# Retention stage: prefix state update moved ahead of a projection, and own-tile loads moved behind prefix-tile loads

**Profiler page.** How to read it: one execution, slowest core, us unless ns; L and a number is a source line. 1 busy time by engine, 2 the same in 40 slices (tenths; PEclk the granted TensorE clock), 3 DMA queues, 4 the chain that set the end, 5 groups by cost and what they waited for, 6 DMA issues and landing times.

```text
span 2147.7 us, 32589 instructions; the slowest of 8 cores (2127.3 to 2147.7 us)
## 1 busy us (share of the span) xinstructions
PE 1834.3 (85%) x11901; PEld 1011.0 (47%) x12000; DVE 887.6 (41%) x1706; ACT 449.0 (21%) x1063; POOL 274.4 (13%) x267
## 2 busy tenths in 40 slices
PE   1789333167999998979999999999999999999997
PEld 1456222133444444434455555555455545545653
DVE  6488888852545454432534112211311231131127
ACT  3454321121434343320320000000000000000014
POOL 3002000000212121110100210121012002101100
PEclk9899555589999999989999999999999999999999
DMA  9652002715747475445655895397287729828604
GB/s 214 154 166 96 1 1 35 120 37 160 112 100 112 100 112 122 82 130 134 60 89 49 119 114 82 51 146 99 20 118 101 96 38 144 113 20 113 64 10 168
DMA packets 307500, 204.23 MB, mean 95 GB/s; under 512 B 219152, under 2 KB 278416, under 8 KB 303632
## 3 DMA queue, kind: packets, MB, share of 16 engines
q0 software_dynamic: 258688, 104.87, 42.0%
q1 hardware_dynamic: 48656, 97.28, 14.5%
HBM read 279.16 MB, written 27.82 MB: 143 GB/s over the span
## 4 chain that ended last, share of the span: by engine, by line
PE 54%; issue 0%; ACT 0%; DVE 0%; DVEq 0%; ACTq 0%
PE ps L1346 32%; PE ps L1370 16%; PE ps L1323 6%; PE ps L238 0%; PE ps L1359 0%; DVE actT L1411 0%; ACT sil L1461 0%; ACT sqs L1468 0%; DVEq L1268 0%; ACT mixT L270 0%; ACT small L1475 0%; DVE small L1434 0%; DVE small L1437 0%; DVEq L1410 0%; ACTq L1460 0%
## 5 line engine op out<-in xcount | busy, mean ns | idle before, releaser
L1346 PE MATMUL ps<-mixT,wgu 128*128 128x384 bf16 x4224 | 689.0, 326 | 1.5 <-ACT mixT L270 1.3
L1346 PEld LDWEIGHTS ps<-mixT,wgu 128*128 128x128 bf16 x4224 | 413.1, 98 | 275.9 <-issue 1.8
L1370 PE MATMUL ps<-w,actT 128*128 128x512 bf16 x1551 | 340.1, 379 | 12.3 <-DVE actT L1411 10.9
L1411 DVE TENSOR_TENSOR actT<-sil,ps 128x384 bf16<-128x384 f32 x132 | 73.2, 555 | 598.1 <-ACT sil L1461 598.1
L1380 DVE TENSOR_TENSOR xn<-xn,ps 128x512 f32<-128x512 f32 x252 | 171.9, 687 | 260.9 <-PE ps L1370 177.0
L1461 ACT ACTIVATE sil<-ps 128x384 f32<-128x384 f32 x132 | 64.8, 491 | 908.2 <-PE ps L1346 908.2
L1370 PEld LDWEIGHTS ps<-w,actT 128*128 128x128 bf16 x1584 | 154.6, 98 | 197.3 <-issue 11.8
L1297 POOL DMA_DIRECT2D wgu<-w_f x88 | 101.2, 1155 | 596.7 <-PE ps L1346 533.0
L997 PE MATMUL ps<-wkv,hTp 128*128 128x512 bf16 x499 | 117.5, 389 | 27.1 <-DMA hTp<-hT_d 13.7
L352 PE MATMUL ps<-ring,wblk 128*128 128x384 bf16 (+1 forms) x768 | 126.3, 326 | 13.9 <-DMA wblk<-w_in 10.6
L393 PE MATMUL ps<-uT,Wop 32*128 32x144 bf16 (+1 forms) x1024 | 30.4, 302 | 123.0 <-ACT wzs L499 74.1
(11 more groups left out here) (208 smaller groups left out, 1576.2 us busy)
## 6 DMA issues: line engine op xcount, KB each, us to landing
wgu<-w_f POOLq DMA_DIRECT2D x88, 512.0 KB, 8.6
w<-w_f POOLq DMA_DIRECT2D x11, 2048.0 KB, 17.3
xa<-xs SPq DMA_DIRECT2D x17, 1024.0 KB, 8.9
hTp<-hT_d SPq DMA_DIRECT2D x32, 512.0 KB, 5.2
xn<-xs SPq DMA_DIRECT2D x9, 1024.0 KB, 7.7
y<-yo SPq DMA_DIRECT2D x18, 512.0 KB, 2.8
hT_d<-ring SPq DMA_DIRECT2D x17, 512.0 KB, 9.5
wqg<-w_in POOLq DMA_DIRECT2D x8, 1024.0 KB, 10.0
```

What stands on the lines that cost most here:

```text
L1346: ins = pe.matmul(ps[pb + x][:, 0:cn], wgu[fc % 3][:, k, x, :], h2T[:, k, c0:c0 + cn], start=(k == 0), stop=(k == 15))
L1370: ins = pe.matmul(ps[4 + cb][:], actT[k][:, ri * 128:(ri + 1) * 128], w2[:, k, cb * 512:(cb + 1) * 512], start=(k == 0), stop=(k == G - 1))
L1411: v.tensor_tensor(out=actT[fi][:, c0:c0 + cn], in0=sil[n % 2][:], in1=ps[(n % 2) * 2 + 1][:, 0:cn], op=ALU.mult).then_inc(s_act, 1)
```

**Starting point.**

- time of the profiled execution: 2149.26 us
- span of its slowest core (core 6): 2147.7 us
- spans of the 8 cores: 2127.3 to 2147.7 us
- median of 3 runs (lowest, highest): 2245.47 us (2146.85, 2305.69)
- TensorE (PE) matmul busy: 1834.3 us, 85%
- VectorE (DVE), ScalarE (ACT), GpSimd (POOL) busy: 887.6, 449.0, 274.4 us
- projections of prefix tiles, `kv_proj` on `hTp`: 117.5 us busy, 27.1 us idle ahead of them
- projections of own tiles, `kv_proj` on `hTo`: 129.2 us busy, 5.3 us idle ahead of them
- mean granted TensorE clock, core 6: 0.941

**Reference program.**

```python
h = rms_norm(x, norm_mix)
u, q, k, v, g = split(h @ w_in)          # D_MODEL 2048, 8 heads of 128
qh, kh, vh = rotary(heads(q), pos), rotary(heads(k), pos) * 128 ** -0.5, heads(v)

def step(r, inp):                        # one chunk of 128 tokens
    qc, kc, vc = inp
    scores = einsum('bhnd,bhmd->bhnm', qc, kc) * mask
    o = einsum('bhnm,bhme->bhne', scores, vc) + einsum('bhnd,bhde->bhne', qc, r) * q_decay
    r_new = r * chunk_decay + einsum('bhmd,bhme->bhde', kc * k_decay, vc)
    return r_new, o
...
x = x + concatenate([s5_out, silu(g) * groupnorm(o)]) @ w_out
```

**Modification.**

`kv_state`, the two matmuls of the state update with their waits, is made a function. For prefix tiles it is called at the head of an iteration, ahead of the projection two tiles further on; for own tiles it stays where it was. The three loads of own tiles, each of three tiles, were the first that SyncE issued in the stage; now each stands behind the load of a prefix tile, that of tile 4, 5 and 6 of the first pass. What is computed and what is loaded stay the same.

```diff
--- before.py
+++ after.py
@@ -913,15 +913,16 @@
         with nc.Block(no_gpsimd_drain=True) as block:
             @block.sync
             def _(sp):
-                for i in range(3):
-                    sp.dma_start(out=hTo[:, 3 * i:3 * i + 3], in_=hT_d[8 + 3 * i:11 + 3 * i].rearrange("t p k c -> p t k c")
-                                 ).then_inc(s_hTo[i], 16)
                 for n in range(4, NTIL):
                     hp, t = tile(n)
                     c = hp * 8 + t
                     if t < 8 and c >= 4:
                         sp.wait_ge(p_kvp, (c - 4) // 8 * NT + (c - 4) % 8 + 1)
                         sp.dma_start(out=hTp[c % 4][:], in_=hT_d[t]).then_inc(s_hTp[c % 4], 16)
+                    if n < 7:
+                        i = n - 4
+                        sp.dma_start(out=hTo[:, 3 * i:3 * i + 3], in_=hT_d[8 + 3 * i:11 + 3 * i].rearrange(
+                            "t p k c -> p t k c")).then_inc(s_hTo[i], 16)
                     sp.wait_ge(d_k, n - 3)
                     if real(n - 4):
                         sp.wait_ge(d_q, rth(n - 4) + 1)
@@ -1012,11 +1013,28 @@
                     if half:
                         ins.then_inc(p_qg, 1)
 
+                def kv_state(p):
+                    t = p % NT
+                    pe.wait_ge(d_k, p + 1)
+                    pe.wait_ge(a_v, p + 1)
+                    if real(p):
+                        pe.wait_ge(a_R, rth(p) + 1)
+                    elif t == 0 and p:
+                        pe.wait_ge(a_R, rth(p))
+                    for x in range(2):
+                        X = slice(x * 128, (x + 1) * 128)
+                        ins = pe.matmul(ps[7][:, X], kh[p % 2][:, X], vh[p % 2][:, X], start=(t == 0 and x == 0),
+                                        stop=(t == 15), skip_group_check=True)
+                    ins.then_inc(p_kv, 1)
+
                 pe.wait_ge(g_qm, 2)
                 kv_proj(0)
                 for n in range(NTIL + 2):
                     p, o = n - 1, n - 2
                     ahead = lead(n)
+                    early = 0 <= p < NTIL and p % NT < 8
+                    if early:
+                        kv_state(p)
                     if ahead:
                         kv_proj(ahead[0])
                     if real(p):
@@ -1056,19 +1074,8 @@
                         ins.then_inc(p_rot, 1)
                     if real(n):
                         qg_proj(n, 1)
-                    if 0 <= p < NTIL and p % NT < 16:
-                        t = p % NT
-                        pe.wait_ge(d_k, p + 1)
-                        pe.wait_ge(a_v, p + 1)
-                        if real(p):
-                            pe.wait_ge(a_R, m + 1)
-                        elif t == 0 and p:
-                            pe.wait_ge(a_R, rth(p))
-                        for x in range(2):
-                            X = slice(x * 128, (x + 1) * 128)
-                            ins = pe.matmul(ps[7][:, X], kh[p % 2][:, X], vh[p % 2][:, X], start=(t == 0 and x == 0),
-                                            stop=(t == 15), skip_group_check=True)
-                        ins.then_inc(p_kv, 1)
+                    if 0 <= p < NTIL and p % NT < 16 and not early:
+                        kv_state(p)
                     if real(p):
                         pe.wait_ge(d_sT, m + 1)
                         if m:
```

**Forecast.** The prediction took TensorE, busy for 85% of the span, to bound the kernel. Steps 12.5 us, less 1 in the last pass, plus 3 in the first, gave about 15 us, from 2149 to 2134 us, range 2120 to 2148.

**Outcome.** The kernel now needs 0.71% less time.

The changed kernel took 2132.59 us (median of 15 runs), the kernel before 2152.59 us. The ratio is 0.9929, with a 95% interval from 0.9913 to 0.9946. Of 2149 us that is 15.3 us less, 11.6 to 18.7 with the interval. Forecast were 2134 us and 15 us less.

What follows compares the result with a forecast made beforehand.

Steps and rivals of the forecast that it cites:

- some 17 steps at 0.75 us: Prefix steps of all passes: each step that loses the wait for the copy of v gains 0.75 us, 12 to 13 us.
- one at the head of each of passes 2 to 4 was expected to stay: First wait for the copy of v in passes 2 to 4 stays, as ScalarE still finishes the previous pass's last tile.
- the wait of 10.0 us ahead of tile 4: First pass: most of this 10 us wait comes back as waits ahead of tiles 6 and 7.
- 3 us for the moved loads: First pass: 3 us of gain remain beyond the steps already counted.
- the landing of tile 7: First pass: tile 7 arrives at about 521 to 525 us in the trace, behind 6.5 MB taking some 31 us.
- 5 us of gain from the slowest core: First pass: the projection of tile 7, which ran at 529.01 us, starts only some 5 us earlier.
- 1 us for a longer wait for a prefix tile: Last pass: about 1 us of the step gain turns into a longer wait for a prefix tile.
- the stages behind keep what is gained: Stages after retention: bound by TensorE, they keep the whole gain of about 15 us.

**Why the prediction was right, and where its terms were off.**

**The main cause.** The retention stage makes four passes, and in each of them TensorE projects eight prefix tiles and then its own tiles. The change gained 15.3 us (ratio 0.9929) because the state update of a prefix tile no longer holds up the copy of v of the tile two further on. That copy needs the buffer that the update reads, and the projection after next needs the copy. Before, update, copy and projection ran one behind the other once per prefix tile, 0.90 us from the start of the update to that of the projection; after, 0.11 us. With the new order alone and the loads left where they were, the ratio was 0.9929 as well. With the old order and a third buffer for v it was 0.9928. Two different ways out of one circle gave one time, and the circle is the cause. The timeline of before shows it in three rows, here in the second pass:

```profile
635.47 0.27 PE L1069 MATMUL ps<-vh,kh 128*128 128x128 bf16 x2
635.84 0.38 ACT L1112 ACTIVATE vh<-ps 128x256 bf16<-128x256 f32 x1 [3.45 <-PE ps L1069]
...
636.37 3.61 PE L997 MATMUL ps<-wkv,hTp 128*128 128x512 bf16 x16 [0.63 <-ACT vh L1112]
```

ScalarE had been idle for 3.45 us ahead of a copy of 0.38 us, and what released it was TensorE's own small matmul. An engine that waits for a helper which waits for the engine itself is what to look for.

**The price of a step.** Forecast were some 17 steps at 0.75 us, 12.5 us. There were 21 waits for the copy, and one at the head of each of passes 2 to 4 was expected to stay, and did, so that the count was 18. A step fell from 4.35 to 3.56 us, by 0.79. The three waits that are left, 3.8 us together, grew from about 1.0 to 1.3 us each; ScalarE then still finishes the last tile of the pass before. Passes 2 and 3 so lost 3.6 and 3.5 us (45.2 to 41.7 and 41.8 us from the first projection to that of tile 9, mean of the 8 cores). This term was right in its mechanism and, at that rate for four passes, some 2 us too small.

**The first pass.** The forecast was right in kind: the wait of 10.0 us ahead of tile 4 came back as shorter ones, though ahead of tiles 5 to 7 and not of 6 and 7 alone, since reordering takes no bytes out of the queue. It was wrong in size. It counted 3 us for the moved loads beyond the steps without waits. The whole pass gained 4.0 us in the traces, and passes 2 and 3 gained 3.6 us by the steps alone, so some 0.4 us was left for the loads. With the order alone it took 43.0 us, with the whole change 42.3 us, and the two kernels had the same ratio, though to 3 or 4 us only.

The traces show where the moved loads lose again what they save. The load of tile 4 must wait until the projection of tile 0 has freed its buffer, and now every own-tile load stands behind it. The first load went out 3.7 us after the pass's first projection, and not 0.5 us ahead of it (means of the cores), and tile 7 landed 33.7 us after that projection, where it landed after 31.1 us with the order alone and after 30.5 before. With the order alone TensorE is held up at tile 4, comes to tile 7 after 35.7 us and finds it there. With the whole change it waits for tile 7 and starts it after 34.1 us, 1.6 earlier, but part of the cores then run this projection at a lower clock, so that tile 8 follows after 4.5 us in place of 3.6. The forecast had the landing of tile 7 right, 31 to 35 us into the pass. It took 5 us of gain from the slowest core, where tile 7 had started after 39.4 us (37.6 as the mean, so 3.5 us of gain), and it left out that the projection of tile 7 would now be the one behind a wait.

With all own-tile loads behind tile 7, this tile landed after 19.7 us, the pass took 35.8 us, no projection in it waited for a prefix tile, and the ratio was 0.9903. The Trainium skill, DMA: Bandwidth & Descriptors, section Queues, rings and completion order, says that on each DMA engine descriptors are consumed in ring order. The trace of before agrees: the load of tile 4, asked for at 493.10, landed at 513.1 and its projection started at 513.50, behind three own-tile loads, 4.5 MB, that had been asked for from 488.98 on and landed at 498.3, 504.5 and 511.4.

**The clock behind a wait.** Windows of core 0 after, with the columns us, PE busy, PEld busy, DVE busy, ACT busy, POOL busy, PEclk, DMA share, GB/s:

```profile
508.20:512.30 4.10, 0.14 (x3) 0.00 (x0) 1.19 (x3) 0.90 (x3) 0.00 (x0) 0.85 1.04 352
512.34:518.50 6.16, 6.10 (x15) 2.18 (x17) 0.00 (x0) 0.00 (x0) 0.00 (x0) 0.55 0.98 327
518.87:522.30 3.43, 3.43 (x16) 1.56 (x17) 1.19 (x3) 0.84 (x3) 0.00 (x0) 1.00 0.98 313
525.97:532.00 6.03, 6.03 (x16) 2.21 (x17) 0.00 (x0) 0.00 (x0) 0.00 (x0) 0.54 0.06 16
```

The projections behind the two waits got a granted clock of 0.55 and 0.54, that is mostly 1.2 GHz in place of 2.4, and took 6.3 us each in place of 3.6. Before, the one wait of 10.0 us cost 2.5 us in this way (6.08 less 3.61); on this core the two waits of 4.00 and 3.37 us cost 2.7 us each. Other cores fared otherwise. This is core 3 in the same execution, with the full clock behind a wait of the same length:

```profile
516.06 3.61 PE L998 MATMUL ps<-wkv,hTp 128*128 128x512 bf16 x16 [3.34 <-DMA hTp<-hT_d]
```

Over the first pass and as the mean of the cores, lower clock behind waits for prefix tiles cost 2.1 us before and 2.0 us after, so the division of the long wait neither saved nor cost clock. The Trainium skill, TensorE: Matmul & The Clock Gate, Part 1, says that TensorE is throttled by default and that activity releases it; the windows of core 0 agree, since the clock was 1.00 again in the projection that followed (518.87).

**The last pass.** The forecast took off 1 us for a longer wait for a prefix tile. It was more: this pass gained 1.3 us with the change and 1.8 with the order alone, where passes 2 and 3 gained 3.6, so about 2 us were given back. With the first load of the output weights issued one tile later, the last pass took 41.6 us like the others (46.3 with the change, on the same four cores), and no prefix tile in it was waited for. The prefix tiles had been late because they shared the DMA engines with that load. The ratio was 0.9906.

**The sum.** 12.5 for the steps, less 1, plus 3 came out at 15, and 15.3 were measured. That the two are so close is in part luck. In the traces the steps gave some 14 us, the last pass took back 2.3 and the first pass added 0.4, 12.4 in all: one term was about 2 us too small, and the other two together about 4 us too large. The interval of the timed runs, 11.6 to 18.7 us, holds both 12.4 and 15; why the timed difference is the larger stays open. That the stages behind keep what is gained held: the output projection's stage took 132.9 and 132.7 us.

**What to carry to other kernels.**

Where the busiest engine waits briefly and often for a small copy, follow the copy's own wait one step further; if it leads back to the busiest engine, either do that engine's small work earlier or give the copy one more buffer, which are worth the same. A long wait for a load can't be reordered away as long as the same bytes stand ahead of the last tile that is needed: count the bytes ahead of the last tile as well as those ahead of the first that waits. And a load that is moved behind one that must wait for a buffer starts as late as that one, so ask what the queue does in the meantime. Faster steps also meet background loads sooner, so ask of each stretch what else uses the DMA engines then.

**What was unexpected of the hardware.**

- The length of a wait didn't tell whether the clock fell behind it. In the changed kernel core 0 waited 3.37 us and took 6.34 us for the next 16 matmuls (clock 0.54); core 3 waited 3.34 us and took 3.61 us. In the last pass core 0 waited 2.40 us and took 3.61 us (clock 1.00), then waited 2.52 us and took 5.20 us (clock 0.68). What decides it is not shown here.
- The DMA engines of core 0 after were full in both stretches that waited, but moved 313 to 352 GB/s in the first pass and only 178 to 210 GB/s in the last. The queues of core 0 of before, 822 to 860 us (packets, MB, share of 16 engines), show why: the output weights' load took 62.4% for 3.68 MB, the plain loads 25.2% for 2.75 MB, so a MB of the former held the engines 1.9 times as long. These are MB as written: that load turns float32 into bf16 and reads two bytes for each that it writes, and by bytes read the two differ little (8.5% and 9.2% per MB).

```profile
q0 software_dynamic: 1815, 3.68, 62.4%
q1 hardware_dynamic: 1608, 2.75, 25.2%
```

- A table of 96 KB behind 4.5 MB in one queue kept VectorE waiting for 8.18 us and TensorE for 4.86 us, in the run with all own tiles behind tile 7.
